# Conditioned attention and expert layer on eight cores: w_ada units placed behind x and behind y, first expert ids from an 8x8 square

### Which function is being tuned?

```python
mod = silu(c) @ w_ada + b_ada                       # w_ada: 1024 x 6144
sh1, sc1, gt1, sh2, sc2, gt2 = split(mod, 6)
h = rmsnorm(x, g_pre_mix) * (1 + sc1) + sh1         # x: 512 x 1024
y = hybrid_mixer(h)                                 # differential + forgetting attention, then @ w_o
x = x + gt1 * rmsnorm(y, g_post_mix)
h = rmsnorm(x, g_pre_ffn) * (1 + sc2) + sh2
s = einsum(h @ w_pq, sub_keys)                      # 8 heads, 2 sides, 128 keys
sv, si = top_k(s, 16)                               # per side
top_s, top_pos = top_k(sv[0][:, None] + sv[1][None, :], 16)
ids = (si[0] * 128 + si[1]) at top_pos              # 16 experts of a head
w = softmax(top_s) * gelu(peer_u[ids] . h)
y = sum over the experts of w * peer_v[ids]
out = x + gt2 * rmsnorm(y, g_post_ffn)
```

### What was edited?

Unit 0 alone is now sent before x. Units 1 to 7 follow behind x without a wait for the first seven (four of them, 3 to 6, land in the space of the second group's projections, and these are sent once the first seven units are summed). Units 20 to 23 are sent once y is made, into the expert slots 7 to 10; VectorE sums them behind the first choice of experts, and gather 7 waits for the sums. w_pq3 and the square of y wait for 20 units in place of 24. The first eight ids are taken from the square of the eight best keys of each side, ahead of the second eight keys. Some small loads on GpSimd's queue wait for x, and the bias product and the forget-gate product take other places on TensorE.

```diff
@@ -44,8 +44,9 @@
-ASIDE = [11, 12]
-ADA_UNITS = 24
+ASIDE = {3: 0, 4: 1, 5: 2, 6: 3, 11: 0, 12: 1, 20: 0, 21: 1, 22: 2, 23: 3}
+ADA_UNITS, LATE = 24, 20
+LATE_SLOT = UV_SLOTS - 4
...
@@ -73,6 +74,11 @@
+
+
+def aside_turn(a):
+
+    return sum(ASIDE[b] == ASIDE[a] for b in ASIDE if b <= a)
...
@@ -290,10 +296,12 @@
         row_width = [OWN, P]
 
         def ada_place(a):
-            return a_aside[:, ASIDE.index(a), :] if a in ASIDE else a_raw[:, ring_index(a) % A_SLOTS, :]
+            if a >= LATE:
+                return uv_rows[:, LATE_SLOT + ASIDE[a], :]
+            return a_aside[:, ASIDE[a], :] if a in ASIDE else a_raw[:, ring_index(a) % A_SLOTS, :]
 
         def ada_loaded(a):
-            return aside_loaded[ASIDE.index(a)] if a in ASIDE else a_loaded[ring_index(a) % A_SLOTS]
+            return aside_loaded[ASIDE[a]] if a in ASIDE else a_loaded[ring_index(a) % A_SLOTS]
 
         def qw_bank(i):
             return 2 + i % 4
...
@@ -327,19 +335,20 @@
 
-            for a in range(A_SLOTS):
-                load_ada(a)
+            load_ada(0)
             for kb in range(TT):
                 sp.dma_start(xr[:, kb, :], x_in[:, kb, :]).then_inc(x_loaded[kb], 16)
-            for a in range(A_SLOTS, ADA1):
+            for a in range(1, ADA1):
                 load_ada(a)
-            for g in range(2):
-                load_q(g)
-                load_k(g)
+            load_q(0)
+            load_k(0)
+            sp.wait_ge(ada_step, 2 * 7)
+            load_q(1)
+            load_k(1)
             for a in range(8, 11):
...
             sp.wait_ge(q_rows_mm, 2)
-            for a in ASIDE:
+            for a in range(11, 13):
                 load_ada(a)
...
@@ -356,15 +365,17 @@
             load_o(1)
-            for a in range(19, ADA_UNITS):
-                load_ada(a)
+            load_ada(19)
             sp.wait_ge(turned, PASSES)
...
                 sp.dma_start(w_pq_sb[j][:, :, :, :], w_pq[j]).then_inc(pq_loaded[j], 16)
-            sp.wait_ge(ada_step, 2 * ADA_UNITS)
+            sp.wait_ge(ada_step, 2 * LATE)
             sp.dma_start(w_pq_sb[3][:, :, :, :], w_pq[3]).then_inc(pq_loaded[3], 16)
+            sp.wait_ge(y_mm, 1)
+            for a in range(LATE, ADA_UNITS):
+                load_ada(a)
 
...
@@ -423,6 +435,8 @@
                 elif n % TOPK == 0:
                     pool.wait_ge(ids_ready, n // TOPK + TOPK // EARLY)
+                if n == LATE_SLOT:
+                    pool.wait_ge(ada_step, 2 * ADA_UNITS)
                 if n >= UV_SLOTS:
                     pool.wait_ge(v_used, n - UV_SLOTS + 1)
...
@@ -467,16 +481,15 @@
             act.wait_ge(gain_ready, 1)
+            for k in range(4):
+                keys_high(2 * k)
+                first_mods(k)
+                keys_high(2 * k + 1)
+            first_mods(4)
             act.wait_ge(bias_mm, 1)
             act.activation(bias_hi[:, :], ps[:, 6, :], ACT.Copy).then_inc(bias_hi_done, 1)
-            for k in range(3):
-                keys_high(k)
+            for k in range(5, KD):
                 first_mods(k)
-            keys_high(3)
-            for k in range(3, KD - 1):
-                keys_high(k + 1)
-                first_mods(k)
-            first_mods(KD - 1)
 
...
@@ -585,7 +598,7 @@
 
-            act.wait_ge(ada_step, 2 * ADA_UNITS)
+            act.wait_ge(ada_step, 2 * LATE)
             act.wait_ge(y_mm, 1)
...
@@ -702,27 +715,27 @@
                             ALU.mult).then_inc(rstd_diag_x_ready, 1)
-            dve.wait_ge(bias_hi_done, 1)
-            V.tensor_tensor(bias_lo[:, :], ps[:, 6, :], bias_hi[:, :].bitcast(F32), ALU.subtract).then_inc(bias_lo_done, 1)
             for k in range(4):
...
                 xt_low(2 * k + 1)
-                if k == 1:
-                    forget_weights(0)
+            forget_weights(0)
+            ada_tiles(2)
+            dve.wait_ge(bias_hi_done, 1)
+            V.tensor_tensor(bias_lo[:, :], ps[:, 6, :], bias_hi[:, :].bitcast(F32), ALU.subtract).then_inc(bias_lo_done, 1)
+            ada_tiles(4)
+            forget_weights(1)
             dve.wait_ge(lam_loaded, 16)
...
             V.tensor_reduce(lam[:, 0:2], lam_prod[:, :, :], X_AXIS, ALU.add).then_inc(lam_dots, 1)
-            ada_tiles(2)
-            forget_weights(1)
 
...
@@ -855,9 +868,6 @@
                                    gsub[:, :], o_rstd[:, :], ALU.mult, ALU.mult).then_inc(diff_ready, 1)
-            ada_tiles(8)
-            mod_out(5)
-
             full = [P, KD, OWN]
...
@@ -899,14 +909,16 @@
                 dve.wait_ge(key_scores, j + 1)
-                for p in range(2):
-                    steps.count(V.max(top_v[:, p, 0:8], s(p)))
-                steps.wait()
-                apart()
+                if j > 0:
+                    for p in range(2):
+                        steps.count(V.max(top_v[:, p, 0:8], s(p)))
+                    steps.wait()
+                    apart()
                 for p in range(2):
                     steps.count(V.match_replace(left[:, p, :], top_v[:, p, 0:8], s(p), REMOVED))
-                for p in range(2):
-                    steps.count(V.max_index(top_i[:, p, 0:8], top_v[:, p, 0:8], s(p)))
+                if j > 0:
+                    for p in range(2):
+                        steps.count(V.max_index(top_i[:, p, 0:8], top_v[:, p, 0:8], s(p)))
                 steps.wait()
...
@@ -918,6 +930,26 @@
+            def first_ids():
+
+                s = lambda p: ps[:, 4, p * P:(p + 1) * P]
+                few = cand_left[:, 0:4, :].rearrange("p a b -> p (a b)")
+                dve.wait_ge(key_scores, 1)
+                for p in range(2):
+                    steps.count(V.max(top_v[:, p, 0:8], s(p)))
+                steps.wait()
+                apart()
+                for p in range(2):
+                    steps.count(V.max_index(top_i[:, p, 0:8], top_v[:, p, 0:8], s(p)))
+                square = [P, 8, 8]
+                steps.after(V.tensor_tensor(few.rearrange("p (a b) -> p a b", b=8), top_v[:, 0, 0:8].unsqueeze(2).to_broadcast(square),
+                                            top_v[:, 1, 0:8].unsqueeze(1).to_broadcast(square), ALU.add))
+                steps.after(V.max(best[:, 0:8], few))
+                apart()
+                steps.count(V.tensor_copy(top_f[:, :, 0:8], top_i[:, :, 0:8]))
+                steps.after(V.max_index(pos[:, 0, 0:8], best[:, 0:8], few))
+                decode(0, 0, EARLY, 8)
+
...
@@ -926,31 +958,29 @@
                                             top_v[:, 1, :].unsqueeze(1).to_broadcast(square), ALU.add))
-                steps.after(V.max(best[:, 0:8], flat(cand)))
-                apart()
-                steps.count(V.max_index(pos[:, 0, 0:8], best[:, 0:8], flat(cand)))
-                if j == 0:
-
-                    steps.wait()
-                    decode(j, 0, EARLY)
+                if j > 0:
+                    steps.after(V.max(best[:, 0:8], flat(cand)))
+                    apart()
+                    steps.count(V.max_index(pos[:, 0, 0:8], best[:, 0:8], flat(cand)))
                 steps.count(V.match_replace(flat(cand_left), best[:, 0:8], flat(cand), REMOVED))
...
                 steps.after(V.max_index(pos[:, 0, 8:16], best[:, 8:16], flat(cand_left)))
-                decode(j, EARLY if j == 0 else 0, TOPK)
-
-            def decode(j, a, b):
-
-                steps.count(V.tensor_scalar(pos[:, 1, a:b], pos[:, 0, a:b], 4, None, ALU.logical_shift_right))
-                steps.after(V.tensor_scalar(pos[:, 2, a:b], pos[:, 0, a:b], 15, None, ALU.bitwise_and))
+                decode(j, EARLY if j == 0 else 0, TOPK, TOPK)
+
+            def decode(j, a, b, side):
+
+                steps.count(V.tensor_scalar(pos[:, 1, a:b], pos[:, 0, a:b], side.bit_length() - 1, None, ALU.logical_shift_right))
+                steps.after(V.tensor_scalar(pos[:, 2, a:b], pos[:, 0, a:b], side - 1, None, ALU.bitwise_and))
                 steps.after(V.tensor_copy(pos_f[:, :, a:b], pos[:, 1:3, a:b]))
-                four = [P, 2, b - a, TOPK]
-                found, key = (match[:, i].rearrange("p (h k) a -> p h k a", h=2)[:, :, a:b, :] for i in range(2))
+                four = [P, 2, b - a, side]
+                found, key = (match[:, i].rearrange("p (h k) a -> p h k a", h=2)[:, :, a:b, 0:side] for i in range(2))
                 steps.after(V.tensor_tensor(found, pos_f[:, :, a:b].unsqueeze(3).to_broadcast(four),
-                                            iota[:, :].unsqueeze(1).unsqueeze(1).to_broadcast(four), ALU.is_equal))
-                dve.wait_ge(level1_done, j + 1)
-                steps.after(V.tensor_tensor(key, found, top_f[:, :, :].unsqueeze(2).to_broadcast(four), ALU.mult))
+                                            iota[:, 0:side].unsqueeze(1).unsqueeze(1).to_broadcast(four), ALU.is_equal))
+                if side == TOPK:
+                    dve.wait_ge(level1_done, j + 1)
```

(55 more changed lines are left out.)

### What does the profiler show before the change?

How to read it: one execution, slowest core, us unless ns; L and a number is a source line. 1 busy time by engine, 2 the same in 40 slices (tenths; PEclk the granted TensorE clock), 3 DMA queues, 4 the chain that set the end, 5 groups by cost and what they waited for, 6 DMA issues and landing times.

```text
span 403.9 us, 4713 instructions; the slowest of 8 cores (387.5 to 403.9 us)
## 1 busy us (share of the span) xinstructions
PE 256.6 (64%) x1812; PEld 154.3 (38%) x1812; DVE 235.5 (58%) x554; ACT 93.0 (23%) x198; POOL 75.9 (19%) x104
## 2 busy tenths in 40 slices
PE   3068389998999999497705765356333466434654
PEld 1047238698998986136501331012110011100111
DVE  1607945688987427528443984596445964454463
ACT  3145517527344432012400300110001100000002
POOL 5540000000000000000723043232402323223000
PEclk9998799999999999889877686665956856686866
DMA  6996999999909999990799999999999999999980
GB/s 162 343 248 248 281 280 342 386 309 327 383 23 280 317 335 330 326 391 15 228 317 329 338 343 344 338 350 341 338 318 339 328 344 341 339 340 345 336 361 26
DMA packets 18390, 121.26 MB, mean 300 GB/s; under 512 B 2062, under 2 KB 2318, under 8 KB 5312
## 3 DMA queue, kind: packets, MB, share of 16 engines
q0 software_dynamic: 9616, 67.80, 49.4%
q1 hardware_dynamic: 8672, 53.03, 39.5%
q10 hardware_dynamic: 80, 0.13, 0.1%
HBM read 120.70 MB, written 0.26 MB: 299 GB/s over the span
## 4 chain that ended last, share of the span: by engine, by line
DMA 51%; PE 24%; DVE 16%; issue 2%; ACT 2%; POOL 2%; SPq 1%; DVEq 0%; POOLq 0%
DMA uv_rows<-in_peer_uv,ids 36%; DMA a_raw<-in_w_ada 9%; DMA xr<-in_x_in 6%; DVE a_raw L673 5%; PE ps L1305 5%; PE ps L1077 4%; DVE uv_rows L973 3%; PE ps L1219 3%; PE ps L1012 3%; PE ps L1014 3%; PE ps L1013 3%; PE ps L1058 2%; POOL uv_rows L428 2%; DVE xt_lo L683 1%; DVE diag L985 1%
## 5 line engine op out<-in xcount | busy, mean ns | idle before, releaser
L1305 PE MATMUL ps<-uv_rows,diag 128*64 128x512 f32 x256 | 92.9, 891 | 98.5 <-DVE diag L985 98.5
L973 DVE CUSTOM_DVE_ANT_0 uv_rows<-uv_rows,ps 128x1024 f32<-128x1024 f32 x64 | 77.4, 1220 | 80.3 <-DMA uv_rows<-in_peer_uv,ids 80.2
L428 POOL DMA_INDIRECT uv_rows<-in_peer_uv,ids x64 | 60.7, 948 | 291.8 <-DVE ids L955 173.0
L1305 PEld LDWEIGHTS ps<-uv_rows,diag 128*64 128x64 f32 x256 | 24.6, 201 | 164.5 <-DVE diag L985 114.9
L673 DVE CUSTOM_DVE_ANT_0 a_raw<-a_raw,silu_row 128x1024 f32<-128x1024 f32 x44 | 51.9, 1221 | 21.8 <-DMA a_raw<-in_w_ada 17.0
L626 ACT ACTIVATE act_sb<-dots 128x4 f32<-128x4 f32 (+2 forms) x19 | 3.9, 205 | 169.9 <-DVE dots L973 169.9
L1012 PE MATMUL ps<-xt_hi,qw_hi 128*128 128x512 f32 (+3 forms) x64 | 20.7, 323 | 0.0
L1013 PE MATMUL ps<-xt_lo,qw_hi 128*128 128x512 f32 (+3 forms) x64 | 20.5, 320 | 0.0
L1014 PE MATMUL ps<-xt_hi,qw_lo 128*128 128x512 f32 (+3 forms) x64 | 20.5, 320 | 0.0
L767 DVE SCALAR_TENSOR_TENSOR qw_lo<-ps,mod,qw_hi 128x512 fp32r<-128x512 f32 x16 | 12.0, 751 | 7.5 <-ACT qw_hi L507 5.6
L1042 PE MATMUL ps<-table_r,relb_rows 97*128 97x512 f32 x16 | 6.8, 609 | 12.4 <-POOL table_r L410 12.4
(11 more groups left out here) (265 smaller groups left out, 421.5 us busy)
## 6 DMA issues: line engine op xcount, KB each, us to landing
a_raw<-in_w_ada SPq DMA_DIRECT2D x22, 1024.0 KB, 15.8
w_pq<-in_w_pq SPq DMA_DIRECT2D x4, 2048.0 KB, 18.2
wo_sb<-in_w_o SPq DMA_DIRECT2D x4, 1024.0 KB, 14.5
xr<-in_x_in SPq DMA_DIRECT2D x4, 512.0 KB, 19.2
wq_diff<-in_w_q SPq DMA_DIRECT2D x2, 1024.0 KB, 11.6
wk_diff<-in_w_k SPq DMA_DIRECT2D x2, 1024.0 KB, 19.3
wq_fox<-in_w_q SPq DMA_DIRECT2D x2, 1024.0 KB, 19.7
wk_fox<-in_w_k SPq DMA_DIRECT2D x2, 1024.0 KB, 22.0
```

The costliest lines, as they stand in the source:

```text
L428: pool.indirect_dma_start(uv_rows[:, n % UV_SLOTS, :], None, peer_uv, bass.IndirectOffsetOnAxis(ap=ids[:, n:n + 1], axis=0)).then_inc(uv_l ...
L973: V.tensor_tensor_reduce(uv_rows[:, slot, 0:D], uv_rows[:, slot, 0:D], ps[:, 5:7, :].rearrange("p a n -> p (a n)"), 1.0, 0.0, ALU.mult, AL ...
L1305: done = mm(ps[half * OWN:(half + 1) * OWN, 0, :], diag[:, g % DIAGS, e, :], uv_rows[:, slot, D + half * HALF:D + (half + 1) * HALF], star ...
```

### How long did it take before?

| | before |
|---|---|
| median of the executions | 405.19 us |
| profiled execution, its own time | 405.7 us |
| its span, slowest core | 403.9 us (cores: 387.5 to 403.9) |
| PE busy | 256.6 us, 64% |
| VectorE (DVE) busy | 235.5 us, 58% |
| moved by DMA | 121.26 MB, mean 300 GB/s |
| DMA in the chain that ended last | 51% of the span |
| of it the gathers `uv_rows<-in_peer_uv,ids` | 36% |
| of it `a_raw<-in_w_ada` | 9% |
| one dot or w_ada product, 128x1024 (L973, L673) | 1.22 us |

### What did the forecast say?

The prediction took the kernel as bound by transfers at its start and in its last half, and by TensorE between. Its terms, 6 + 4 + 2.5 + 2.5 - 2 = 13 us, gave 392 us, range 385 to 399 us.

### Faster or slower?

Run time went down by 2.2%.

| | before | changed |
|---|---|---|
| median | 405.43 us (404.98 to 405.89, 4 executions) | 396.63 us (396.15 to 396.84, 4 executions) |
| profiled execution, its own time | 405.7 us | 396.8 us |
| span of its slowest core | 403.9 us | 395.0 us |
| first gather, slowest core | 191.8 us | 176.7 us |
| last dot, slowest core | 394.4 us | 385.7 us |

The ratio is 0.9781, 95% interval 0.9764 to 0.9798: 8.8 us faster. The last three rows hold the story in short. The gathers start 15.1 us earlier, but the stretch from the first gather to the last dot gets 7 us longer.

The account below looks back on a forecast made before the run.

Parts of the forecast that it names:

- x and the first weights: At the start: x about 6 us earlier, the first group's weights 6 us earlier, landing near 55 us; counted as 6 us.
- TensorE's wait behind y for the last w_ada units: Behind the output projection: TensorE's idle time from about 163.6 to 168.7 us, waiting for units 20 to 23, goes; 4 us.
- Those rows at full clock: First rows behind that wait: without the pause they run fast, not 0.50 us each, and the turned x1 comes 2.5 us earlier.
- The first ids from the 8x8 square: At the choice of experts on VectorE: the square skips the second eight keys and halves the decode; 2.5 us.
- The give-back where the late units meet the first gathers: At the first gathers, behind 6 MB of w_pq: the four late units' transfers cost 2 us, subtracted from the gain.
- whether the queue would run dry: At gather 7, held some 16 us behind the first ids: seven gathers, some 21 us of transfer, should keep the queue filled.
- The other side, 409 us: Behind y and at the start: late units stall VectorE, gather 7 some 15 us late, start gains nothing; 0.06 for slower.
- From there to the end nothing changes: From the first gathers to the end: 64 MB still move with DMA at 0.99, so no gain or loss.

### Why was the prediction right, and where a step of it failed?

The prediction was 392 us, in a range of 385 to 399. The kernel took 396.63 us: faster, inside the range, 4.6 us above the likeliest case. "Late units" below are units 20 to 23 of w_ada, which are now sent behind y.

**The main cause of the gain** is that the DMA engines idle less. The same 121.26 MB are moved, and the idle time of the 16 engines falls from 43.2 to 28.4 us of the span (shares of 89.3% of 403.9 and 92.8% of 395.0 us); the bytes themselves kept them busy 5.9 us longer, which leaves the 8.9 us of the span. Added one after another, the parts give: the new start alone 400.4 us, 5.1 under its before; with the first ids from the 8x8 square 398.7 us; with the late units 396.6 us. The last two steps, 1.7 and 2.0 us, are little beside the noise.

**x and the first weights: 6 us forecast, 3.5 us on the trace.** x was forecast 6 us earlier and its scaling came 9.9 us earlier (20.9 instead of 30.8 us). That did not help as such, since the wait moved to the first group's query weights, for which TensorE stood 4.4 us. The key weights, forecast near 55 us, were on hand at about 55.9 and 60.9 us (60.5 and 63.0 before), and the key products started at 57.98 instead of 61.52 us. The forecast counted 15 MB at 300 GB/s; in the first 22 us only 252 GB/s were moved. With the old start put back the changed kernel took 399.75 us, 3.1 us more.

**TensorE's wait behind y for the last w_ada units: 4 us forecast, 5.1 us found.** The output projection ended at 163.65 us and TensorE waited until 168.72; now the shift rows (the first matmuls with w_pq) start as the projection ends.

**Those rows at full clock: 2.5 us forecast, about 3.2 us found.** The first four shift rows took 1.03 us instead of 1.98, the other twelve 2.79 instead of 4.78. From the end of the projection to the scaled x1 it was 5.2 us instead of 13.5, and of these 8.3 us the pause makes up 5.1. The granted clock was 0.50 between 168.7 and 174 us before, behind the pause, and 1.00 between 160 and 176 us after. TensorE now stays at its upper level, 2.4 GHz. This agrees with the Trainium skill, "TensorE: Matmul & The Clock Gate", Part 1, which has the clock halved by default and released by activity.

**The first ids from the 8x8 square: 2.5 us forecast, 2.9 us found at the ids, and nothing at the end.** From the first maxima to the ids it is 3.6 us instead of 6.5. But with the first ids taken from the 16x16 square again, and all else as changed, the kernel took 395.98 us against 396.63: its gathers started 3.0 us later and met DMA engines that were busy with w_pq and the late units in any case. The prediction added the term as if the gathers still had an idle DMA in front of them; it was its own move of the late units that took this away.

**The give-back where the late units meet the first gathers: 2 us forecast, 6 to 7 us found. This is the step that failed.** Up to the ids the sum was right to a tenth (15.0 forecast, 15.1 measured), but partly by luck: the output projection ended only 3.9 us earlier where the forecast had 6, and the three terms behind it were larger than forecast by as much (5.1, 3.2 and 2.9 us for 4, 2.5 and 2.5). Then the slowest core's last dot came only 8.7 us earlier. The prediction had asked only whether the queue would run dry behind the first seven gathers; it did not (DMA share 1.00 from 180 to 195 us). What it missed is the other side of this. Four late units are 4.2 MB, at 340 GB/s an estimated 12 us of transfer, and the hole that they were to fill had shrunk: 12.6 us of idle DMA before, but only 6 x 0.38 + 4 x 0.96 = 6.1 us between 170 and 180 us once the ids came 15 us sooner, read from the kernel that loads only an eighth of their bytes. The other 6 us stand in the same stream as the gathers. That kernel, with the sums and the wait of gather 7 kept, took 391.55 us, 5.1 us less than the changed one and near the 392 us of the forecast. With each of gathers 7 to 10 waiting only for the unit in its own slot, gather 7 went out 7 us sooner behind gather 0 and the kernel took 395.92 us, so the wait is not the main cause. The Trainium skill, "DMA: Bandwidth & Descriptors", section "Queues, rings and completion order", says that each DMA engine takes turns between the queues that have work for it; this trace agrees, as the last unit, issued at 161.2 us on SyncE's queue, was on hand only at 192.0 us, while the gathers issued from 176.7 us on were moved as well: VectorE found the first three landed when it turned to them at 194.8 us.

The prediction also put at nothing what the units left behind. From 140 to 160 us, when most of them had come in before, the DMA share fell from 0.99 to 0.72, 5.6 us of new idle time; with the units before y again it was 0.94. So behind y 12.6 us of idle time went, and ahead of it 5.6 us came. Whether other loads could fill this new hole was not tried.

**The other side, 409 us,** had the late units stall VectorE and gather 7 by 15 us with the DMA idle, and the start gain nothing. VectorE did stand 2.4 us for the last of them, and gather 7 went out 18 us behind gather 0, but from 160 us on the DMA engines were busy throughout, and the start did gain.

**"From there to the end nothing changes"** nearly held: from the dot of gather 7 to the last dot it took 173.7 us in the mean of the cores instead of 172.5.

### What carries over to other kernels?

Before summing what several parts of a change win ahead of a stage that is bound by transfers, count the idle time of the DMA engines in front of it. Between y and the gathers it was 12.6 us here, and the first part that fills it leaves little for the rest: beside the late units the first ids were worth nothing. That the idle time removed bounds what the parts win together is reasoned from the windows, and no run tested it as a rule. Moving a load into a gap is worth the gap only if the gap is still there after the other parts have moved the work around it, and if the place that the load leaves does not become a gap of its own (5.6 us here). And a load that comes earlier (x by 9.9 us) is worth only as much as the loads behind it let it be: the key products started 3.5 us earlier.

### What did the runs show of the hardware?

- TensorE's clock falls around waits as short as a few us. Before the change, after a wait of 5.1 us behind the output projection, the granted clock was 0.50 from 168.7 to 174 us. At the start of the changed kernel, after standing 2.4 us, it was 0.53 from 40 to 42 us; then TensorE stood 4.4 us for the query weights, and behind this it was 0.50 from 48 to 53 us. There 16 matmuls of 512 columns took 6.57 us, where the same 16 took 3.65 us in the kernel before, right behind other matmuls. Whether these 2.9 us cost the start anything was not tried, as the key weights behind them also landed late.
- The cores differ more before y than behind it. Before, their first gathers started between 178.9 and 191.8 us, while the gather stretch was 199.6 to 202.6 us on all of them. With the late units behind y the first gathers lie within 7.1 us, with them before y and all else as changed 14.3 us apart. On the mean core the late units win nothing (last dot 382.1 against 381.1 us without them), on the slowest 2.9 us in the profiled executions and 2.1 us of span over all four: the metric takes the slowest, so narrowing the spread counts. Why the cores differ at all before y was not tried.
- Gathers of 128 rows of 8 KB run at 337 to 343 GB/s with the DMA share at 0.99, and at the same rate beside a plain load on another queue (341 GB/s from 180 to 195 us).
